# One opening block: x is normed by thirds of its tokens while TensorE makes the memory's keys and values

## The diff under test

The blocks of constants, of turning x, of norming x, of turning the memory, of norming it and of its keys and values are replaced by one block, `start_up`, ahead of `project_in`. All loads go through one ring of six slots of 128 x 1024 in the order of `items`. Each engine has one fixed order of work in which the two norms, the transposes and the memory's products are interleaved. x is normed in three chunks of 352 tokens, with a ring of four for the unsplit values. The keys (`kT`) and values (`v_rows`) are allocated outside the part of the projections and stay in SBUF through them. The small weights `w_ab` are loaded and split here too, and no longer in `project_in`. The store of `xT` is issued behind all loads and waited for at the end of the block. The constants' instructions are the same apart from their order.

```diff
+RING = 6
+K_LAG = 2
+def start_up(nc, k, io, tmp, xT, high, low, wt, w_ab, w_ab_high, w_ab_low, kT, v_rows):
+    tiles = 2 * KT
+    items = [("mem", 0), ("mem", 1), ("rows_a", 0)] + [("x", t) for t in range(6)] + [("kv", 0), ("kv", 1)]
+    items += [("x", t) for t in range(6, NT)] + [("kv", 2), ("rows_g", 0), ("kv", 3), ("rows_g", 1), ("kv", 4), ("rows_g", 2)]
+    items += [("kv", t) for t in range(5, tiles)]
+    place = {item: j for j, item in enumerate(items)}
+    transfers = {"mem": 1, "x": 1, "kv": 1, "rows_a": 6, "rows_g": 2}
+    x_size = [min(P, N - t * P) for t in range(NT)]
+    sums_of = {"mem": 0, 0: KT, 1: 2 * KT, 2: 3 * KT}
+    with ExitStack() as ctx:
...
+        ring = sb("ring", [P, RING, D])
+        mem_flat = sb("mem_flat", [P, KT * M])
+        memT = mem_flat[:, :].rearrange("p (c m) -> p c m", m=M)
+        k_rows = mem_flat[:, :].rearrange("p (m d) -> p m d", d=D)
+        memn = sb("memn", [P, KT, M])
+        vT = sb("vT", [P, K_LAG + 1, M])
+        sq = sb("sq", [P, 3, CH])
+        root, rinv = sb("root", [P, CH]), sb("rinv", [P, CH])
+        full = sb("full", [P, 4, CH])
+        ps_t = ctx.enter_context(nc.psum_tensor("su_t", [P, 3, 512], F32))
+        ps_sum = ctx.enter_context(nc.psum_tensor("su_sum", [P, 512], F32))
+        ps_kv = ctx.enter_context(nc.psum_tensor("su_kv", [P, 2, 512], F32))
+        ps_r = ctx.enter_context(nc.psum_tensor("su_r", [P, 2, 512], F32))
...
+        def kv_bank(t):
+            return (ps_t if t % 4 >= 2 else ps_kv)[:, t % 2, 0:M]
+        def slot(kind, t):
+            return ring[:, place[kind, t] % RING, :]
+        def landed_count(kind, t):
+            j = place[kind, t]
+            return 16 * sum(transfers[name] for name, _ in items[j % RING:j + 1:RING])
+        def slot_free(sp, kind, t):
+            if kind in ("mem", "x"):
+                sp.wait_ge(turned, 2 * t + 2 + (2 * MT if kind == "x" else 0))
+            elif kind == "kv":
+                sp.wait_ge(product_done, t + 1)
+            else:
+                sp.wait_ge(chan_turned, 1 if kind == "rows_a" else t + 2)
...
+            for j, (kind, t) in enumerate(items):
+                s, dst = j % RING, ring[:, j % RING, :]
+                if j >= RING:
+                    slot_free(sp, *items[j - RING])
+                if kind == "mem":
+                    sp.dma_start(dst, io["mem"][t * P:(t + 1) * P, :]).then_inc(landed[s], 16)
+                elif kind == "x":
+                    sp.dma_start(dst[0:x_size[t], :], io["x"][t * P:t * P + x_size[t], :]).then_inc(landed[s], 16)
...
+                if (kind, t) == ("kv", 8):
+                    for u in range(2):
+                        load_weights(sp, wt, io["w_in"], run_column("conv", 0, u), u, u, first=True)
+            sp.wait_ge(x_kept, 2 * NT)
+            sp.dma_start(tmp["xT"], xT[:, :, :]).then_inc(x_saved, 16)
+            sp.wait_ge(rows_kept, KT)
+            sp.dma_start(io["out_mem_k"].rearrange("(t p) c -> p t c", p=P), k_rows).then_inc(kv_out, 16)
+            sp.wait_ge(rows_kept, tiles)
+            sp.dma_start(io["out_mem_v"].rearrange("(t p) c -> p t c", p=P), v_rows[:, :, :]).then_inc(kv_out, 16)
+            sp.wait_ge(small_in, 48)
+            sp.wait_ge(x_saved, 16)
+            sp.wait_ge(kv_out, 32)
...
+            def bank_free(q):
+                if 3 <= q < 7:
+                    pe.wait_ge(mem_kept, q - 2)
+                elif q >= 7:
+                    pe.wait_ge(x_kept, q - 6)
+            def turn(kind, t):
+                arrive(kind, t)
+                size = P if kind == "mem" else x_size[t]
+                for half in range(2):
+                    q = 2 * t + half + (0 if kind == "mem" else 2 * MT)
+                    bank_free(q)
+                    for c in range(4):
+                        at = (4 * half + c) * P
+                        last = pe.transpose(ps_t[:, q % 3, c * P:c * P + size], slot(kind, t)[0:size, at:at + P],
+                                            k["ident"][0:size, 0:size])
+                    last.then_inc(turned, 1)
...
+            def add_squares(of, width):
+                e0 = sums_of[of]
+                for c in range(KT):
+                    pe.wait_ge(squared, e0 + c + 1)
+                    if c == 0 and e0:
+                        pe.wait_ge(rooted, e0 // KT)
+                    pe.matmul(ps_sum[:, 0:width], k["ones"][:, :], sq[:, (e0 + c) % 3, 0:width],
+                              start=(c == 0), stop=(c == KT - 1)).then_inc(summed, 1)
+            def product(t):
+                arrive("kv", t)
+                if t == 2:
+                    pe.wait_ge(x_kept, 2 * NT)
+                elif t >= 4:
+                    pe.wait_ge(kv_kept, t - 3)
+                w = slot("kv", t).rearrange("p (k c) -> p k c", c=P)
+                for kk in range(KT):
+                    if t == 0:
+                        pe.wait_ge(mem_normed, kk + 1)
+                    last = pe.matmul(kv_bank(t), w[:, kk, :], memn[:, kk, :], start=(kk == 0), stop=(kk == KT - 1))
+                last.then_inc(product_done, 1)
+            def turn_kv(t):
+                pe.wait_ge(kv_kept, t + 1)
+                if t < 2:
+                    pe.wait_ge(chan_kept, 4)
+                else:
+                    pe.wait_ge(rows_kept, t - 1)
+                src = kT[:, t, :] if t < KT else vT[:, t % (K_LAG + 1), :]
+                for m in range(MT):
+                    last = pe.transpose(ps_r[:, t % 2, m * P:(m + 1) * P], src[:, m * P:(m + 1) * P], k["ident"][:, :])
+                last.then_inc(kv_turned, 1)
+            pe.wait_ge(made, 1)
+            for t in range(MT):
+                turn("mem", t)
+            turn_channels(0)
+            turn("x", 0)
+            pe.wait_ge(filled, 4)
+            add_squares("mem", M)
+            for t in range(1, 3):
+                turn("x", t)
+            add_squares(0, CH)
+            for t in range(3, 6):
+                turn("x", t)
+            for t in range(2):
+                product(t)
+            add_squares(1, CH)
+            for t in range(6, NT):
+                turn("x", t)
+            product(2)
+            turn_channels(1)
+            product(3)
+            pe.wait_ge(chan_kept, 1)
+            turn_channels(2)
+            add_squares(2, CH)
+            product(4)
+            pe.wait_ge(chan_kept, 2)
+            turn_channels(3)
+            behind = 0
+            for t in range(5, tiles):
+                product(t)
+                for _ in range(2 if t - K_LAG > behind and t >= KT else 1):
+                    turn_kv(behind)
+                    behind += 1
+            for t in range(tiles - K_LAG, tiles):
+                turn_kv(t)
...
+            def square_x(n, cs):
+                tiles_of_chunk = -(-(n + 1) * CH // P)
+                act.wait_ge(x_kept, 2 * tiles_of_chunk)
+                square(n, cs, xT[:, :, chunk(n)], CH)
+            def find_root(i, width):
+                act.wait_ge(summed, KT * (i + 1))
+                if i:
+                    act.wait_ge(inverted, i)
+                act.activation(root[:, 0:width], ps_sum[:, 0:width], ACT.Sqrt, bias=k["eps"][:, 0:1], scale=1.0 / D).then_inc(rooted, 1)
+            def raise_x(n, cs):
+                for c in cs:
+                    j = KT * n + c
+                    act.wait_ge(normed, j + 1)
+                    act.copy(high[:, c, chunk(n)], full[:, j % 4, :]).then_inc(high_made, 1)
+            def keep_kv(t):
+                act.wait_ge(product_done, t + 1)
+                if t >= KT + K_LAG + 1:
+                    act.wait_ge(kv_turned, t - K_LAG)
+                dst = kT[:, t, :] if t < KT else vT[:, t % (K_LAG + 1), :]
+                act.copy(dst, kv_bank(t)).then_inc(kv_kept, 1)
+            act.wait_ge(mem_kept, 2 * MT)
+            square("mem", range(KT), memT, M)
+            act.wait_ge(filled, 4)
+            keep_x(0)
+            find_root(0, M)
+            keep_x(1)
+            keep_x(2)
+            square_x(0, range(KT))
+            for t in range(3, 6):
+                keep_x(t)
+            find_root(1, CH)
+            square_x(1, range(4))
+            keep_kv(0)
+            square_x(1, range(4, KT))
+            keep_x(6)
+            keep_kv(1)
+            keep_x(7)
+            keep_x(8)
+            find_root(2, CH)
+            raise_x(0, range(4))
+            square_x(2, range(4))
+            keep_kv(2)
+            raise_x(0, range(4, KT))
+            square_x(2, range(4, KT))
+            keep_kv(3)
+            find_root(3, CH)
+            raise_x(1, range(4))
+            keep_kv(4)
+            raise_x(1, range(4, KT))
+            keep_kv(5)
+            raise_x(2, range(4))
+            keep_kv(6)
+            raise_x(2, range(4, KT))
+            for t in range(7, tiles):
+                keep_kv(t)
...
+            def invert(i, width):
+                dve.wait_ge(rooted, i + 1)
+                if i == 1:
```

(239 more changed lines are left out.)

120 lines of the change are left out of this document (removed).

## What the kernel has to compute

```python
h = rmsnorm(x, norm_mix_g)                       # x: (1056, 1024)
p = h @ w_in                                     # 11 blocks of columns, 11280 in all
kv = rmsnorm(mem_prompt, mem_norm_g) @ w_mem_kv  # (256, 1024) @ (1024, 2048)
mk, mv = kv[..., :1024], kv[..., 1024:]          # outputs, and used in the attention:
s = einsum('bthd,bmhd->bhtm', m_q, mk) * 256 ** -0.5
ym = einsum('bhtm,bmhd->bthd', softmax(s), mv)
...                                              # short convolution, gated DeltaNet, merge
x = x + peer(rmsnorm(x, norm_ffn_g), ...)        # expert FFN, most of the time
```

## Where the time went without the edit

| what | value |
|---|---|
| median of three runs | 6275.6 us |
| profiled execution, its own time | 6274.85 us |
| profiled execution, span | 6273.3 us |
| TensorE matmul busy | 5831.7 us (93%) |
| VectorE busy | 3492.8 us (56%) |
| ScalarE busy | 1328.4 us (21%) |
| mean granted TensorE clock | 0.955 |

### One profiled run, no edit

The page is one execution under the profiler, slowest core; times in us unless marked ns, Lnnn a source line. Parts: engine busy times, 40 slices in busy tenths (PEclk is TensorE's granted clock), DMA queues, the critical chain, the costliest instruction groups (busy, mean ns, idle before and its releaser), DMA issues. The chain is left out here.

```text
span 6273.3 us, 98954 instructions
## 1 busy us (share of the span) xinstructions
PE 5831.7 (93%) x37440; PEld 5693.8 (91%) x37440; DVE 3492.8 (56%) x8580; ACT 1328.4 (21%) x2356; POOL 862.2 (14%) x521
## 2 busy tenths in 40 slices
PE   5999999777888689899999999999999999999999
PEld 4999999667878489799999999999999999999998
DVE  2236200133666335379999999555565555555565
ACT  2113111121332111322233333212111111112111
POOL 1333323002343123323200000000000000000000
PEclk7999999887999699899999999999999999999999
DMA  2222222342111154411134333533333333333332
GB/s 77 62 71 95 95 92 95 107 132 68 34 34 38 32 172 126 125 63 54 53 116 157 140 140 137 174 82 96 88 88 95 85 99 81 102 81 95 88 85 72
DMA packets 706248, 584.61 MB, mean 93 GB/s; under 512 B 384632, under 2 KB 628344, under 8 KB 703073
## 3 DMA queue, kind: packets, MB, share of 16 engines
q1 hardware_dynamic: 663736, 425.63, 23.1%
q10 hardware_dynamic: 41184, 152.59, 6.9%
q0 software_dynamic: 1152, 4.19, 0.2%
HBM read 410.77 MB, written 171.59 MB: 93 GB/s over the span
## 5 line engine op out<-in xcount | busy, mean ns | idle before, releaser
L2839 DVE TENSOR_TENSOR yT<-yT,ex_y 128x352 f32<-128x352 f32 x1536 | 800.4, 521 | 917.7 <-PE ex_y L2731 917.7
L2093 PE MATMUL ea_banks<-h_high,ea_uT_high 128*128 128x352 f32 x3072 | 1011.1, 329 | 0.0
L2093 PE MATMUL ea_banks<-h_high,ea_uT_low 128*128 128x352 f32 x3072 | 989.9, 322 | 0.0
L2093 PE MATMUL ea_banks<-h_low,ea_uT_high 128*128 128x352 f32 x3072 | 989.2, 322 | 0.0
L2731 PE MATMUL ex_y<-ex_c_high,w_mb_high 128*128 128x352 f32 x3024 | 977.1, 323 | 4.2 <-DVE yT L2839 4.2
L2731 PE MATMUL ex_y<-ex_c_low,w_mb_high 128*128 128x352 f32 x3024 | 974.1, 322 | 0.0
L2731 PE MATMUL ex_y<-ex_c_high,w_mb_low 128*128 128x352 f32 x3024 | 972.8, 322 | 0.0
L320 PE MATMUL p_in<-h_high,w_in_high 128*128 128x352 f32 x2112 | 681.9, 323 | 0.0
L320 PE MATMUL p_in<-h_low,w_in_high 128*128 128x352 f32 x2112 | 677.5, 321 | 0.0
L320 PE MATMUL p_in<-h_high,w_in_low 128*128 128x352 f32 x2112 | 676.8, 320 | 0.0
L2093 PEld LDWEIGHTS ea_banks<-h_low,ea_uT_high 128*128 128x128 f32 x3072 | 582.3, 190 | 0.0
(11 more groups left out here) (474 smaller groups left out, 9864.8 us busy)
## 6 DMA issues: line engine op xcount, KB each, us to landing
ex_gate<-tmp_gates SPq DMA_DIRECT2D x128, 528.0 KB, 6.4
w_mb_raw<-in_peer_v SPq DMA_DIRECT2D x128, 512.0 KB, 5.6
ea_u_raw<-in_peer_u ACTq DMA_DIRECT2D x126, 512.0 KB, 3.7
w_in_raw<-in_w_in SPq DMA_DIRECT2D x88, 512.0 KB, 3.8
tmp_acts<-ea_coef ACTq DMA_DIRECT2D x64, 528.0 KB, 2.7
tmp_gates<-yT SPq DMA_DIRECT2D x11, 3072.0 KB, 9.0
tmp_gates<-sg_out SPq DMA_DIRECT2D x11, 3072.0 KB, 9.8
ex_kept<-tmp_acts SPq DMA_DIRECT2D x64, 528.0 KB, 7.0
```

Of the source, the lines that this page charges most:

```text
L2093: last = pe.matmul(acts.banks[:, n, 0:CH], a[:, c, :], b[:, c, chunk(n)], start=(c == 0 and a is acts.uT_high[s] and b is high), stop=(c = ...
L2839: dve.tensor_tensor(at, at, ps_y[:, n, 0:CH], ALU.add).then_inc(summed, 1)
```

## Expected

The prediction took TensorE to bound the new opening block. From 6275 us before, 92.3 us saved behind the projections less 12 us in the opening gave 80 us, less about 1 us in the attention: 6197 us, range 6183 to 6213.

## On the chip

Change in run time: -1.4%.

With the change the kernel takes 6186.64 us, the median of four runs (6185.03 to 6191.96), against 6275.23 us before (6273.23 to 6278.73, four runs). The ratio is 0.986, 95% interval 0.9843 to 0.9877: 88.6 us less by the medians. In a second comparison, on another chip, it was 6190.17 against 6277.28 us, ratio 0.9859 (0.9842 to 0.9875). The profiled execution took 6187.85 us, with a span of 6186.3 us.

What follows compares the result with a forecast made beforehand.

Steps and rivals of the forecast that it cites:

- In both places TensorE is mostly waiting: Opening, and stretch between projections and attention over memory: TensorE mostly waits; idle 41.28 us when the projections begin.
- 92.3 us leave behind the projections: Between projections and attention: the memory's work leaves, so the attention's first load is issued 92.3 us earlier.
- The opening grows by 12 us: Opening, now with the memory's work: first projection product at about 123 us, 12 us later than before.
- TensorE's work: Opening block: products, sums and turns of memory and x, with constants, 107 us at the old clock, less 10.
- The start: Opening block, ahead of the first transpose: 5 us added by estimate.
- The last store: Opening block: 5 us added by estimate for the last store.
- a steadier clock: Opening block: with sums that overlap their squares, 10 us taken off TensorE's 107 us by estimate.
- the allowance for waits: Opening block: 8 us of waits before the products begin, and 8 us more that the fixed order brings.
- The attention starts from a TensorE at a lower clock, 1 us: Attention over memory: it starts from a cooler TensorE, which takes about 1 us off the saving.
- The strongest way to the other side: Opening: in-order queues interlock, products take twice their time, some 95 us added, about 6290 us; chance of slower 0.02.

## Looking back

### Why the prediction was right, and where it missed

The forecast was 6197 us within 6183 to 6213, from 92.3 us saved behind the projections, 12 us lost in the opening and 1 us lost in the attention. The kernel took 6186.64 us, 88.6 us less than before.

**The main cause.** In the opening TensorE stood still for 75.0 of 110.9 us, and behind the projections the memory's blocks kept it busy for 71.2 of 92.3 us. The new block puts that second work into the idle time of the first and removes waits between blocks: the work of both now takes 114.6 us instead of 203.3, with 17.8 us idle instead of 96.1. The rest of the 88.6 us, 10.4 us, is the same work in less busy time, at a higher granted clock (0.98, against 0.71 and 0.87 before). The traces of the runs split the 88.6 us in three, by when the projections' first product and the attention's first load start. Each part is good to 2 or 3 us:

- 47.5 us from handling x in one block by thirds. With x alone in the block and the memory left behind the projections, the kernel took 6232.5 us against 6280.64, and the first product of the projections came at 63.48 us instead of 110.94. Of this, 11.9 us is the wait for the store of xT at a block's end: moving that wait alone to the end of the next block brought the first product from 110.94 to 99.03 us and made the kernel before 11.1 us faster (6266.22 against 6277.28). By the timelines alone, with no run of their own, 10.9 us more come from loading x without waiting for the constants, 3.1 us from having the small weights `w_ab` ready, and 21.6 us from turning and norming x by thirds.
- 23.6 us from merging the memory's loading, turning, norm and first weights into that block. With the products held until x was normed, all in the one block, the memory cost 132.17 - 63.48 = 68.7 us ahead, not the 92.3 us that its own blocks took behind. The memory's products used to begin 25.4 us after its first load. This part is what the runs leave over; none tested its pieces.
- 17.6 us from running the products while VectorE and ScalarE norm x. Holding them back moved the first product from 114.62 to 132.17 us and the kernel to 6204.9 us against 6280.64. By the kernels' times it is about 12 us, with intervals that overlap.

Moving the memory's blocks ahead, with keys and values kept in SBUF but nothing merged, gave a ratio of 0.9998 (6278.59 against 6280.64 us). So the place is not the gain. It is what makes the merging possible.

**In both places TensorE is mostly waiting: wrong for the second.** In the memory's stretch it was busy for 71.2 of 92.3 us. The forecast did not rest on it, as it counted the memory's products in full. But it hides where the room was: 75.0 of the 96.1 us of idle time lay in the opening.

**92.3 us leave behind the projections: right.** The attention's first load went from 1245.61 to 1157.0 us, 88.6 us earlier, and the opening is 3.7 us longer; together 92.3.

**The opening grows by 12 us: the right sign, but it grew by 3.7, so the term was too large by 8 us.** Three parts of it held. TensorE's work was put at 97 us and measured 96.8 us. The start was put at 5 us and the first transpose stood at 4.81. The last store was put at 5 us, and 114.62 - 110.0 = 4.6. The 97 us were right in sum more than in detail: 10 us had been taken off for a steadier clock and for sums that overlap their squares, but the sums fell only from 22.7 to 21.4 us, the transposes of x and the memory from 18.8 to 13.5, and a memory tile with its turn from 3.85 us to 3.67 (its products start at 93.75, 97.42 and 101.09 us). The step that failed is the allowance for waits: 8 us before the products and 8 us more that the fixed order would bring. All of TensorE's waits in the block after the first load came to 110.0 - 4.8 - 96.8 = 8.4 us, half of what was allowed: 2.5 us before the products began at 29.44 us and 5.9 us behind. Up to there TensorE's row is:

```profile
4.81:29.44 24.63, 22.17 (x104) 17.69 (x105) 8.13 (x14) 13.64 (x29) 0.00 (x0) 0.93 0.63 207
```

Neither allowance was read from a row. These are the largest waits behind the first load, with total, count and longest:

```profile
PE su_r L350 <- DVE su_mem_flat L498: 3.4, 3, 1.8
PE su_sum L326 <- ACT su_sq L402: 2.3, 2, 1.3
PE su_t L307 <- ACT xT L395: 1.4, 2, 1.1
```

**The attention starts from a TensorE at a lower clock, 1 us: no sign of it.** No row had given this 1 us. From the first to the last of its score products it took 1345.6 - 1250.0 = 95.6 us before and 1257.1 - 1161.4 = 95.7 us after.

**The strongest way to the other side, queues that interlock and make each product take twice its time: it did not happen.** With six load slots and two or three PSUM banks per kind, no single wait of TensorE was longer than 1.8 us after the first load.

**The store's price.** In the kernel before, the store of xT, 4224 KB, landed 11.4 us after its issue (the row gives KB and us to landing):

```profile
tmp_xT<-xT SPq DMA_DIRECT2D x1, 4224.0 KB, 11.4
```

The Trainium skill, "DMA: Bandwidth & Descriptors", section "Anatomy of one DMA — SWDGE (gpsimd) path", fits a transfer as about 2.0 us and its bytes at 436 GB/s, measured for transfers issued by GpSimd; that would be an estimated 11.9 us. The trace's 11.4 us agrees, though here the queue was SyncE's. After the change, beside other transfers, the same store took 15.0 us and delayed nothing.

### What to carry to other kernels

Sum the bottleneck engine's busy time over all serial stages that surround a long one, not only over the stage at hand. If a stage in which it idles doesn't depend on one that keeps it busy, merged they can cost little more than its busy time (here 114.6 us for 96.8 us of work), while moving one beside the other gave nothing. For the merged time, count each engine's work once and read the waits from rows; two round allowances of 8 us were twice the waits that came. And look at what a block's end waits for: the wait for a store that nobody reads yet was 11.9 us here, and could stand one block later.

### What the runs showed of the hardware that was not expected

**VectorE slows beside GpSimd, for some operations.** In the timeline after, GpSimd splits the first weight tiles between 61 and 69 us, and VectorE's operations on two SBUF inputs lengthen to two to five times their usual 0.52 us (subtraction) and 0.58 us (scale), while a copy from PSUM at 63.40 us took its usual 0.39 us:

```profile
62.58 2.35 POOL L108 TENSOR_TENSOR w_in_low<-w_in_raw,w_in_high 128x1024 fp32r<-128x1024 f32 x1
...
63.71 1.60 DVE L493 TENSOR_TENSOR h_low<-su_full,h_high 128x352 fp32r<-128x352 f32 x1
...
65.35 1.24 DVE L487 SCALAR_TENSOR_TENSOR su_full<-xT,chan_a,su_rinv 128x352 f32<-128x352 f32 x1
66.29 2.51 POOL L108 TENSOR_TENSOR w_in_low<-w_in_raw,w_in_high 128x1024 fp32r<-128x1024 f32 x1
66.51 2.67 DVE L493 TENSOR_TENSOR h_low<-su_full,h_high 128x352 fp32r<-128x352 f32 x1
```

With x alone in the block the same overlap stretched four scales to 7.68 us where four otherwise take 2.07 us. There VectorE was the bound, so by estimate this cost up to 7.68 - 2.07 = 5.6 us; no run tested it. With the memory in the block and GpSimd's work held until x was split, no subtraction was over 0.527 us. The Trainium skill, "GPSIMD Engine Reference", section "1. Specifications", says that GpSimd's way to SBUF is shared with VectorE and collides with instructions that read two SBUF inputs. The trace agrees: the operations that lengthened, to 1.24, 1.60 and 2.67 us, have two.

**Removing that slowdown gained nothing, and the clock took some back.** With GpSimd's split held back in the new block, the kernel took 6189.07 us against 6280.64 (ratio 0.9852, against 0.986 and 0.9859 for the change itself). VectorE had about 25 us to spare there. TensorE's waits for VectorE were 1.0 us shorter, but its busy time in the block rose from 96.8 to 98.2 us: after 80 to 86 us with TensorE busy for 3.62 of 6 us, the granted clock in 86 to 90 us was 0.67 (0.50, the 1.2 GHz level, in its first half). After the change, with 3.51 of 6 us busy just before, it stayed at 1.00, the 2.4 GHz level:

```profile
86.00:90.00 4.00, 4.00 (x14) 3.27 (x13) 0.00 (x0) 0.00 (x0) 3.92 (x3) 0.67 0.98 423
```
```profile
86.00:90.00 4.00, 4.00 (x22) 3.54 (x23) 0.54 (x2) 0.17 (x1) 0.00 (x0) 1.00 1.18 478
```

In the other trace of the changed kernel it stayed at 1.00 too, with 3.52 of 6 us busy. So two timelines this close can differ in the clock. With the lower clock came 1.4 us more of busy time, more than the 1.0 us of waits that the edit removed, and in such a kernel waits of this size cannot be priced closer than a microsecond or two.
